# Column sums of the Ada vectors in a four-layer transformer kernel: transposes and a DVE reduce instead of fp32 products with ones

**Trace summary.** How to read it: one execution, slowest core, us unless ns; L and a number is a source line. 1 busy time by engine, 2 the same in 40 slices (tenths; PEclk the granted TensorE clock), 3 DMA queues, 4 the chain that set the end, 5 groups by cost and what they waited for, 6 DMA issues and landing times. The chain is left out here.

```text
span 1806.0 us, 35803 instructions
## 1 busy us (share of the span) xinstructions
PE 1747.5 (97%) x14215; PEld 1709.8 (95%) x14215; DVE 1382.4 (77%) x1621; ACT 912.2 (51%) x1267; POOL 261.5 (14%) x423
## 2 busy tenths in 40 slices
PE   6999999999999999999999999899999998899999
PEld 5999999999999999989999998899999997699999
DVE  6767798687668877767967789769888898778555
ACT  3433377763335433456533366566444556655443
POOL 1411110011002011010110134411110121200000
PEclk9999999999999999999999999999999998999999
DMA  9988857459876888746697847335889492137450
GB/s 347 372 305 277 298 171 256 152 176 327 298 270 233 281 286 289 261 176 221 239 320 258 298 160 252 106 121 198 298 301 286 136 242 98 48 129 256 166 184 24
DMA packets 256071, 411.42 MB, mean 228 GB/s; under 512 B 17975, under 2 KB 200801, under 8 KB 255841
## 3 DMA queue, kind: packets, MB, share of 16 engines
q1 hardware_dynamic: 223032, 290.79, 49.2%
q0 software_dynamic: 32432, 119.04, 17.7%
q10 hardware_dynamic: 504, 0.18, 0.0%
HBM read 408.90 MB, written 2.63 MB: 228 GB/s over the span
## 5 line engine op out<-in xcount | busy, mean ns | idle before, releaser
L2678 DVE TENSOR_TENSOR lo<-raw,hi 128x2048 fp32r<-128x2048 f32 (+1 forms) x257 | 582.0, 2267 | 234.5 <-ACT hi L2512 234.0
L2512 ACT CAST hi<-raw 128x2048 fp32r<-128x2048 f32 (+1 forms) x266 | 498.4, 1876 | 387.2 <-PE dacc L2244 186.1
L2242 PE MATMUL up<-operand_hi,hi 128*128 128x256 f32 x1952 | 554.4, 284 | 3.6 <-DVE lo L2678 3.6
L2243 PE MATMUL up<-operand_lo,hi 128*128 128x256 f32 x1952 | 553.8, 284 | 0.0
L2244 PE MATMUL up<-operand_hi,lo 128*128 128x256 f32 x1952 | 553.6, 284 | 0.0
L2242 PEld LDWEIGHTS up<-operand_hi,hi 128*128 128x128 f32 x1952 | 375.9, 193 | 4.5 <-DVE lo L2678 4.4
L2243 PEld LDWEIGHTS up<-operand_lo,hi 128*128 128x128 f32 x1952 | 376.0, 193 | 0.0
L2244 PEld LDWEIGHTS up<-operand_hi,lo 128*128 128x128 f32 x1952 | 375.9, 193 | 0.0
L2242 PE MATMUL dacc<-act_hi,hi 128*128 128x256 f32 x1056 | 300.6, 285 | 3.4 <-DVE act_lo L2891 3.4
L2244 PE MATMUL dacc<-act_hi,lo 128*128 128x256 f32 x1056 | 299.8, 284 | 0.0
L2243 PE MATMUL dacc<-act_lo,hi 128*128 128x256 f32 x1056 | 299.2, 283 | 0.0
(11 more groups left out here) (432 smaller groups left out, 2784.4 us busy)
## 6 DMA issues: line engine op xcount, KB each, us to landing
ada<-in_ada_w_dram POOLq DMA_DIRECT2D x224, 512.0 KB, 6.0
raw<-in_ffn_wg_dram SPq DMA_DIRECT2D x88, 512.0 KB, 4.9
raw<-in_ffn_wu_dram SPq DMA_DIRECT2D x88, 512.0 KB, 5.3
raw<-in_ffn_wd_dram SPq DMA_DIRECT2D x88, 512.0 KB, 5.1
raw<-in_ffn_w_up_dram SPq DMA_DIRECT2D x88, 512.0 KB, 4.5
raw<-in_ffn_w_down_dram SPq DMA_DIRECT2D x46, 512.0 KB, 4.4
raw<-in_hg_w_in_dram SPq DMA_DIRECT2D x32, 512.0 KB, 6.0
raw<-in_attn_w_qkv_dram SPq DMA_DIRECT2D x24, 512.0 KB, 7.0
```

The lines of the kernel that those rows point to most:

```text
L2242: pe.matmul(o, stat[0], mov[0], start=start, stop=False, skip_group_check=True)
L2243: pe.matmul(o, stat[0], mov[1], start=False, stop=False, skip_group_check=True)
L2512: last = act.copy(put(slab(hi, s, SPL)), take(slab(raw, s, RAW)))
L2678: last = dve.tensor_tensor(put(slab(lo, s, SPL)), take(slab(raw, s, RAW)), put(slab(hi, s, SPL)).bitcast(F32), ALU.subtract)
```

**Timings so far.**

- Median of 3 runs: 1806.57 us
- Lowest, highest: 1805.0, 1807.66 us
- The profiled execution (its span): 1806.0 us
- Instructions: 35803
- TensorE busy: 1747.5 us, 97%
- VectorE busy: 1382.4 us, 77%
- ScalarE busy: 912.2 us, 51%
- GpSimd busy: 261.5 us, 14%
- DMA: 411.42 MB, 228 GB/s over the span

**Task.**

```
mod = silu(c) @ ada_w[i] + ada_b[i]             # 9 vectors of 1024 a layer (6 in the second block)
h = rms_norm(x) * (1 + scale) + shift           # two of the vectors
x = x + gate * sublayer(h)                      # a third one (0.5 * gate for SwiGLU)
```

**Modification.** For 28 of the 30 vectors the sum over the partitions goes another way. A new `ada_turn` transposes the eight blocks of `ada_acc` with the identity on PE into two PSUM banks (128x1024), and `mod_vector` then reduces them on DVE along the free axis to 128x8 (`turned_sum`, new) and adds the bias. Vectors 0 and 1 keep the products.

The left vectors' `mod_vector` moves from the end of the next norm into the residual before it, behind `scale_gain` and ahead of the first update of x; `norm_sums` gets a wait for it, since the squares' sums use the first bank of `misc`, too. In the FFN among the `gained` phases (F2), PE waits before the loop until ACT has kept the row. In A, PE waits for all heads' outputs before the transposes, which go to both banks of `up`. In H the transposes move ahead of the last token product (m = 15), into `dacc`, with a wait for `hq_done`; DVE's `mod_vector(23)` moves ahead of `operand_rest(0)`, and PE's wait for it from turn(2) to out(0). A semaphore that nothing waited for is dropped. The lists of semaphore names and of parameters, which change with it, are left out here.

```diff
@@ -135,6 +135,7 @@
         small = sb("small", 160)
+        turned_sum = sb("turned_sum", KB)
         work = sb("work", 12500)
@@ -297,7 +298,7 @@
-            i = phases.index(p)
+            i = norm_list.index(p)
             q = phases[i - 1] if i else None
@@ -605,7 +606,8 @@
             out(2, lambda: head_turn(3))
-            ada_sum(7, o=bank(up, 1))
+            pe.wait_ge(S["o_done"], HEADS)
+            ada_turn(7, o=up)
             out(3)
@@ -924,7 +926,7 @@
             operand_rest(3)
-            mod_vector(7, psum=bank(up, 1))
+            mod_vector(7, psum=up)
             residual("A")
@@ -1234,8 +1236,6 @@
                 pe.wait_ge(S["g_taken"], 4 if c == 3 else 3)
-                if c == 2:
-                    pe.wait_ge(S["mod_done"], 24)
                 for j in range(4):
@@ -1260,6 +1260,9 @@
                     pe.wait_ge(S["hv_done"], 1)
+                if m == 15:
+                    pe.wait_ge(S["hq_done"], 4)
+                    ada_turn(23, o=dacc)
                 if m < 12:
@@ -1274,8 +1277,8 @@
             turn(1)
-            ada_sum(23, o=bank(up, 1))
             pe.wait_ge(S["ho_done"], 4)
+            pe.wait_ge(S["mod_done"], 24)
             out(0)
@@ -1521,9 +1524,9 @@
             split_lo(b + 17)
+            mod_vector(23, psum=dacc)
             operand_rest(0)
             operand_rest(1)
-            mod_vector(23, psum=bank(up, 1))
             dve.wait_ge(S["hn_root"], 6)
@@ -2370,6 +2373,14 @@
+            def ada_turn(v, it=0, o=misc):
+
+                pe.wait_ge(S["ada_step"], KB * (v + 1) + KB * it)
+                pe.wait_ge(S["mod_done"], v + it)
+                for k in range(KB):
+                    last = pe.transpose(o[:, k * P:(k + 1) * P], ada_acc[:, k * P:(k + 1) * P], ident[:, :])
+                last.then_inc(S["ada_summed"], 1)
+
             def keep_warm(o, n):
@@ -2379,6 +2390,8 @@
                 n = norm_list.index(name)
+                if left_vector(name) is not None:
+                    pe.wait_ge(S["mod_done"], left_vector(name) + 1)
                 whole = n == 0 or name in gained
@@ -2446,14 +2459,16 @@
                 down(1)
+                if p in gained:
+                    pe.wait_ge(S["row_kept"], gained.index(p) + 1)
                 with pe.Fori(0, (FI - 3) // 2) as it:
...
                         if p in five_vectors and i == 3:
-                            ada_sum(v, it)
+                            ada_turn(v, it)
                         down(i - 1, it)
                 if v is not None:
-                    ada_sum(v + 4 if p in five_vectors else v)
+                    ada_turn(v + 4 if p in five_vectors else v)
                 down(FI - 1, stop=True)
@@ -2548,7 +2563,7 @@
                     act.wait_ge(S["gain_ready"], 2)
-                    act.activation(gain_weight[:, :], gain_sq[:, :], ACT.Identity, bias=eps_col).then_inc(S["weight_ready"], 1)
+                    act.activation(gain_weight[:, :], gain_sq[:, :], ACT.Identity, bias=eps_col)
                     split_hi(0)
@@ -2716,14 +2731,20 @@
-            def mod_vector(v, it=0, psum=bank(misc, 1)):
+            def mod_vector(v, it=0, psum=misc):
...
                     o, b = modcol[:, bass.ds(it * KB + v * KB, KB)], cols[:, bass.ds(it * KB + v * KB, KB)]
-                dve.tensor_tensor(o, psum[:, 0:KB], b, ALU.add).then_inc(S["mod_done"], 1)
+                if v < 2:
+                    dve.tensor_tensor(o, bank(misc, 1)[:, 0:KB], b, ALU.add).then_inc(S["mod_done"], 1)
+                    return
+                dve.tensor_reduce(turned_sum[:, :], psum[:, 0:D].rearrange("p (k n) -> p k n", k=KB), AX,
+                                  ALU.add).then_inc(S["ada_reduced"], 1)
+                dve.wait_ge(S["ada_reduced"], v - 1 + it)
+                dve.tensor_tensor(o, turned_sum[:, :], b, ALU.add).then_inc(S["mod_done"], 1)
@@ -2763,8 +2784,6 @@
                                              ALU.add, ALU.subtract).then_inc(S["norm_lo"], 1)
-                if left_vector(name) is not None:
-                    mod_vector(left_vector(name))
                 if n == 0:
@@ -2803,6 +2822,7 @@
+                q = norm_list[phases.index(p) + 1]
                 v = MODS[p][2]
@@ -2812,9 +2832,9 @@
                 if p != phases[-1]:
-                    scale_gain(norm_list[phases.index(p) + 1])
-
-                q = norm_list[phases.index(p) + 1]
+                    scale_gain(q)
+                if left_vector(q) is not None:
+                    mod_vector(left_vector(q))
                 v = MODS[q][0] if q in raw_first else 0
```

More of the change, by code:

```diff
@@ L205, in build @@
         names = """hi_done lo_done slab_used x_loaded rows_loaded const_done c_in cols_psum c_ready
-            ada_step ada_summed mod_done x_turned squared raw_hi_done raw_lo_done gate_scaled gate_full up_scaled presummed presummed_g sums_done sums_g_done
-            sqrt_done rstd_done spread gain_ready weight_ready row_kept scaled norm_hi norm_lo
+            ada_step ada_summed ada_reduced mod_done x_turned squared raw_hi_done raw_lo_done gate_scaled gate_full up_scaled presummed presummed_g sums_done sums_g_done
+            sqrt_done rstd_done spread gain_ready row_kept scaled norm_hi norm_lo
             bank_done row_in out_turned out_scaled operand_ready x_done silu_done prod_done acthi_done
@@ L464, in heads_bank, with pe_attention @@
             return bank(misc, s - 2) if s < 4 else bank(dacc, (s - 4) % 3)
-        def pe_attention(pe, slab_ready, col_product, row_product, down_product, operand_stat, operand_mov, ada_sum, token_product,
+        def pe_attention(pe, slab_ready, col_product, row_product, down_product, operand_stat, operand_mov, ada_turn, token_product,
                     gain_sum, raw_products, keep_warm):
@@ L926, in dve_attention, with pe_gating @@
             operand_rest(3)
-            mod_vector(7, psum=bank(up, 1))
+            mod_vector(7, psum=up)
             residual("A")
         PE_MIX["A"], ACT_MIX["A"], DVE_MIX["A"] = pe_attention, act_attention, dve_attention
-        def pe_gating(pe, slab_ready, col_product, row_product, down_product, operand_stat, operand_mov, ada_sum, token_product,
+        def pe_gating(pe, slab_ready, col_product, row_product, down_product, operand_stat, operand_mov, ada_turn, token_product,
                     gain_sum, raw_products, keep_warm):
@@ L1167, in build, with pe_hgrn @@
         turn_banks = [bank(misc, 0), bank(up, 0), bank(up, 1), bank(misc, 1)]
-        def pe_hgrn(pe, slab_ready, col_product, row_product, down_product, operand_stat, operand_mov, ada_sum, token_product,
+        def pe_hgrn(pe, slab_ready, col_product, row_product, down_product, operand_stat, operand_mov, ada_turn, token_product,
                     gain_sum, raw_products, keep_warm):
@@ L1597, in nsa_pool_scale, with pe_nsa @@
                                    ALU.mult).then_inc(S["nearly_scaled"], 1)
-        def pe_nsa(pe, slab_ready, col_product, row_product, down_product, operand_stat, operand_mov, ada_sum, token_product,
+        def pe_nsa(pe, slab_ready, col_product, row_product, down_product, operand_stat, operand_mov, ada_turn, token_product,
                     gain_sum, raw_products, keep_warm):
@@ L2486, in _ @@
                 else:
-                    PE_MIX[p](pe, slab_ready, col_product, row_product, down_product, operand_stat, operand_mov, ada_sum,
+                    PE_MIX[p](pe, slab_ready, col_product, row_product, down_product, operand_stat, operand_mov, ada_turn,
                               token_product, gain_sum, raw_products, keep_warm)
```

**After the run.** The edit saved 0.93% of the run time.

The changed kernel takes 1791.5 us (median of 4 runs, 1791.1 to 1792.2) against 1807.1 in the runs beside it, a ratio of 0.9907 (95% interval 0.9895 to 0.9920). By the ratio the change gains 16.8 us, with an interval of 14.5 to 19.0; the forecast was 21.0 gained and 1785.6 us. The time is inside the range (1781.5 to 1793), but nearer to rival B's 1792.4 than to the forecast itself. The profiled execution has a span of 1789.5 us, 16.5 less than before.

The account below looks back on a forecast made before the run. TensorE bounds the kernel, busy 97% of the span. Terms: 18.4 − 0.92 + 0.77 + 0.92 + 0.6 + 0.77 + 0.92 + 0 − 0.5 = 21.0 us gained, so 1785.6 us; range 1781.5 to 1793.

Parts of the forecast that it names:

- rival B: All phase ends: DVE late, by a reduce of 1.68 or a late last tile; gain 14.2, 1792.4 us; chance 10%.
- the main term: Loops of five FFN-like phases, four trips each: 20 shorter turns at 0.92 us gain 18.4 us.
- DVE's two waits: Loop trip, behind the addition: DVE's waits for ACT's high parts, 1.28 and 1.42 us, hold its 2.17 us of lateness.
- rival E: Every turn: transposes run one after another, 2.18 us for eight; 10 us slower, 1816 us; chance 2%.
- Rival D: After each turn: TensorE's clock falls, costing 67 us against 21 gained; 1852 us; chance 3%.
- Rival C: Loops: slabs come too late, so their gain doesn't arrive and 3.5 us are left; 1803 us; chance 4%.
- the part on the loop's turns: FFN-like loops: DVE's added work fits, 18.4 us gained; ada loads go 1.25 later, F2's last turn gives nothing (−0.92).
- the tile is then about 0.3 late, of which I give the end 0.15: End of F0: the last ada tile, its load taking 6.3 us, comes 0.3 late, cutting the gain from 0.92 to 0.77.
- The four ends: Ends of F0, F1, F2, F3: gains of 0.77, 0.92, 0 and 0.6 us, with F2's lost loop turn at −0.92.
- H's "−0.5": Phase H: the chain to the first out product slips, its start moving from 1199.14 to about 1199.6; loss 0.5 us.
- A, C1 and C0: Ends of these phases: gains of 0.77 us in A, 0.92 in C1 and 0 in C0.
- if F2 and the ends give all and H costs nothing: Best outcome within the likeliest case: 24.8 us gained, 1781.8 us.

Follow-up runs that it names:

- the second profile: The changed kernel run again without any edit, with a profile of its own: 1792.1 us, ratio 0.9906.
- without the reduce: Changed kernel with the sum over the partitions left out for the 28 vectors; DVE adds the bias to the first eight columns: 1784.1 us, ratio 0.9865.
- the fourth tile early: DVE takes ada tile 3 ahead of a low split: on the changed kernel 1782.3 and 1783.3 us; on the kernel before 1805.8 us.

**Why the prediction was right in its direction and too high in its sum.**

The mechanism held, the main term to 1%: 20 turns gave 18.3 us for 18.4, because PE bounds the loops and DVE's two waits took up its lateness. The turn measured 0.88 for 0.87, the reduce 1.22 for 1.22, so rival E (2.18 a turn) is out, and the Trainium skill's 275 ns in "TensorE: Matmul & The Clock Gate", "Part 4: PE-mode transpose", is about the length of one transpose in this trace (272 ns) and not its price in a row of eight. Rival D's fall of the clock behind each turn didn't come: the loop's trips were granted 1.00. Rival C is out, the loops' gain arrived.

The step that failed is in the part on the loop's turns, "the tile is then about 0.3 late, of which I give the end 0.15". The issue came 1.1 us nearer to the last turn (11.0 us ahead of it before, 9.9 after) and 1.5 in F2 (9.5 after), for the 1.25 of the prediction. But I let each load land as it had before (6.3, 5.8, 7.1 and 6.4 us in the four phases). After, it took 7.5, 6.7, 6.4 and 6.9, and in the second profile 6.9, 6.5, 7.1 and 8.1. DVE waited 0.7 to 2.3 us for the tile; at each of these ends PE's wait for act_lo is DVE's wait less 0.3, which makes 3.7 and 4.8 us in sum. The four ends were to give 0.77 + 0.92 − 0.92 + 0.6 = 1.4 us and gave −1.1 and −2.2. Had the loads landed as before, the later issue alone would have left these ends about 0.9 us (an estimate from these rows: what each load took longer than before, or less, is taken off its end's wait). So the landing is the term that was mis-sized, by some 2 and 3 us. Why it grew is not shown: without the reduce the loads were issued 11.0 us ahead, as before the change, and still took 6.6, 6.5, 7.6 and 7.5.

I had taken F2's 7.1 us as F2's alone; in the other phases the loads then took 6.5 to 8.1. This is the second half of rival B, "the last tile lands as F2's did". Its gain of 14.2 is nearer to the measured 16.8 than my 21.0, but in part by luck: the reduce of 1.68, the lost loop turns (F2's too, for which I had put −0.92) and the lost ends of A and C1 did not come.

The second step is H's "−0.5": it measured 1.5 to 1.8 in the profiles, 1.3 of it by the change (8.8 against 10.1 us at full clock). I had let the 1.42 us of reduce and addition run in DVE's 0.61 us of waiting for ACT and in the slack behind it. But that wait goes with a stretch at half clock just ahead of it in the one profile that I read (table by stretch, the kernel before):

```profile
1187.50:1190.90 3.40, 2.90 (x13) 2.91 (x14) 0.56 (x2) 3.36 (x5) 1.31 (x3) 0.50 0.80 243
```

In the three profiles with H as before and the clock at 1.00 there, DVE does not wait at this place; in the profile of the kernel before with the tile early, with 6.8 us at half clock there, it waits 2.05 us. At full clock DVE is through its low split (1176.24 with the tile early) when ACT's operand is nearly there (1176.40), so the reduce lies on the path whole.

A, C1 and C0 went as forecast (0.7, 0.91 and 0). Of the 21.0 us the ends of F0 to F3 took 2.4 and H 1.3 in the first profile, which leaves 17.3; the span gained 16.5. Of what is left 0.26 is F2's at the start of G; the rest is smaller than what the stretches at half clock move between two executions, and no run here separates it from them.

The best version run takes the change, the fourth tile early and H as before: 1782.0 and 1782.9 us, ratios 0.9853 and 0.9859; with H as changed 1782.3 and 1783.3, which the times do not tell apart. The forecast's "if F2 and the ends give all and H costs nothing" was 1781.8.

**What to carry to other kernels.**

Where work moves from the engine that bounds to one that has gaps, the loop's average (26.9 of 35.4 us) says whether it fits, but the last trip, behind which nothing hides lateness, says what the end is worth. A buffer ring ties the moved work to the transfers: what is late is the release of a place, so ask for each load how long before its use it will be issued and give it at least the longest landing seen in any phase, not the one that this load had before (here even the longest, 7.1, was passed by 8.1). A wait that is to hide new work is worth a look at the granted clock ahead of it: it may belong to one execution. And ask for every place what stood on the path there: eight products that lay over a wait for another engine cost next to nothing, and moving them lost 1.3 us.

**What the runs showed of the hardware that was not expected.**

The same 512 KB load in the same place of the same kernel landed after 6.4 us in one profile and 7.1 in another (F2), and after 6.9 and 8.1 (F3). With its issue two microseconds earlier in the trip it took 5.0 to 6.0 at the four ends. Over all twelve profiles, the last loads of F0 to F3 took 5.0 to 6.1 us where they were issued 12 us or more ahead of the last turn (24 loads), 5.8 to 7.6 at 11.0 (8 loads) and 6.4 to 8.1 at 9.5 to 9.9 (16 loads). The kernels differ in more than this, so it is what was seen and not a rule.

Where TensorE's clock fell differed between two profiles of one kernel, too. At the end of F3, with PE having waited 2.05 us, the second profile of the changed kernel shows the lower of the two levels right behind the wait (timeline of PE, then the table by stretch with the columns of rows 2):

```profile
1035.75 0.36 PE L2245 MATMUL dacc<-act_hi,hi 128*128 128x256 f32 x1 [2.05 <-DVE act_lo L2911]
```

```profile
1036.20:1039.60 3.40, 3.40 (x19) 3.40 (x18) 2.61 (x5) 1.45 (x4) 0.00 (x0) 0.50 0.15 59
```

In the first one PE waited 0.83 us at the same place and no such stretch followed, nor did one behind its wait of 1.47 us in F0. Over the span behind the first 60 us the trace of the kernel before has 31 us at 0.50, the two of the changed kernel 33 and 38, and the two with the fourth tile early 23 and 33. A stretch on which PE is full costs half its length, so several microseconds between two executions come from there, as much as the interval of a ratio. Whether fewer waits bring fewer of these stretches stays open. At C0's end one stands behind PE's wait for act_lo in ten of the twelve profiles, and in two none does, behind waits of 1.06 and 2.40 us; so no rule is shown.

In H the eight transposes of the changed kernel fell into such a stretch (table by stretch):

```profile
1176.80:1178.50 1.70, 1.70 (x11) 1.70 (x10) 1.63 (x4) 1.70 (x3) 0.00 (x0) 0.50 1.02 395
```

From their first start to the next product's it took 1.57 us there, for 0.79 in the loop (98.94 to 99.73). The clock had fallen ahead of them, at about 1173, when PE had stood in small products with waits between them, so they suffered the fall and did not start it.
